# A hybrid decoder layer with experts: late adaLN vectors summed on VectorE and spread by DMA, output projection by token tile and column half

**Profiler page.** How to read it: one execution, slowest core, us unless ns; L and a number is a source line. 1 busy time by engine, 2 the same in 40 slices (tenths; PEclk the granted TensorE clock), 3 DMA queues, 4 the chain that set the end, 5 groups by cost and what they waited for, 6 DMA issues and landing times.

```text
span 1214.2 us, 13953 instructions
## 1 busy us (share of the span) xinstructions
PE 1108.7 (91%) x5493; PEld 516.6 (43%) x5493; DVE 317.1 (26%) x782; ACT 179.7 (15%) x379; POOL 20.9 (2%) x33
## 2 busy tenths in 40 slices
PE   3999899989999999999999999999999999989996
PEld 0788788543444443333333333333333333333332
DVE  1545574443122112121111111111121111111113
ACT  2214752241001001100100010001000100010002
POOL 1012000000000000000000000000000000000000
PEclk9999999999999999999999999999999999999998
DMA  9996343888999999999999999999999999999994
GB/s 352 345 343 222 116 141 129 311 332 352 426 425 425 426 426 426 428 425 428 425 427 426 426 427 425 426 429 425 426 426 426 425 427 426 426 427 426 426 426 185
DMA packets 70576, 461.10 MB, mean 380 GB/s; under 512 B 5706, under 2 KB 30706, under 8 KB 36661
## 3 DMA queue, kind: packets, MB, share of 16 engines
q1 hardware_dynamic: 67488, 456.16, 91.8%
q10 hardware_dynamic: 3061, 4.58, 1.2%
HBM read 459.68 MB, written 1.05 MB: 379 GB/s over the span
## 4 chain that ended last, share of the span: by engine, by line
DMA 47%; PE 46%; DVE 3%; ACT 1%; issue 1%; SPq 0%; DVEq 0%
DMA ring<-in_w_e 45%; PE ps L664 14%; PE ps L420 10%; PE ps L690 9%; PE ps L624 3%; PE ps L604 2%; PE ps L539 2%; DMA ring<-in_w_ada 2%; PE ps L617 1%; PE ps L679 1%; PE ps L508 1%; PE ps L418 1%; ACT z_p L1265 1%; PE ps L675 0%; PE ps L516 0%
## 5 line engine op out<-in xcount | busy, mean ns | idle before, releaser
L664 PE MATMUL ps<-ring,z_attn 128*64 128x512 f32 x2048 | 461.9, 596 | 61.7 <-DMA ring<-in_w_e 59.7
L664 PEld LDWEIGHTS ps<-ring,z_attn 128*64 128x64 f32 x2048 | 152.1, 136 | 352.5 <-issue 223.3
L690 PE MATMUL ps<-ring,z_q 128*64 128x512 f32 x1024 | 226.8, 594 | 2.7
L420 PE MATMUL ps<-z_h,ring 128*128 128x256 f32 x672 | 147.4, 380 | 1.1 <-DVE z_h L753 1.1
L690 PEld LDWEIGHTS ps<-ring,z_q 128*64 128x64 f32 x1024 | 84.6, 137 | 122.8 <-issue 114.9
L420 PEld LDWEIGHTS ps<-z_h,ring 128*128 128x128 f32 x672 | 126.7, 190 | 19.7 <-DVE mod_a L748 1.3
L1421 ACT ACTIVATE z_attn<-z_attn 128x512 f32<-128x512 f32 x32 | 20.2, 630 | 762.2 <-DVE z_attn L1131 762.2
L1131 DVE TENSOR_SCALAR z_attn<-ps 128x512 f32<-128x512 f32 x32 | 22.1, 691 | 424.0 <-PE ps L664 424.0
L1143 DVE COPY z_q<-ps 128x512 f32<-128x512 f32 x32 | 22.1, 692 | 207.4 <-PE ps L690 207.4
L624 PE MATMUL ps<-z_q 64*128 64x512 f32 x264 | 65.6, 615 | 0.8 <-DVE z_q L1143 0.8
L604 PE MATMUL ps<-z_h,z_t 128*64 128x512 f32 x264 | 62.5, 592 | 0.0
(11 more groups left out here) (246 smaller groups left out, 624.4 us busy)
## 6 DMA issues: line engine op xcount, KB each, us to landing
ring<-in_w_e SPq DMA_DIRECT2D x192, 2048.0 KB, 33.3
ring<-in_w_ada SPq DMA_DIRECT2D x24, 1024.0 KB, 7.0
ring<-in_w_in SPq DMA_DIRECT2D x22, 1024.0 KB, 11.9
ring<-in_w_out SPq DMA_DIRECT2D x4, 1024.0 KB, 4.9
z_attn<-in_x ACTq DMA_DIRECT2D x1, 1024.0 KB, 5.1
z_gate<-in_x ACTq DMA_DIRECT2D x1, 1024.0 KB
out<-z_lru ACTq DMA_DIRECT2D x2, 512.0 KB, 2.6
z_lru<-in_b_e ACTq DMA_DIRECT2D x3, 256.0 KB, 8.8
```

What stands on the lines that cost most here:

```text
L420: mm = pe.matmul(dst, w[:, k, i * P:(i + 1) * P], h_t[:, k, :], start=(k == 0), stop=(k == KT - 1))
L664: mm = pe.matmul(ps[64 * c:64 * (c + 1), 4 + b, :], hsel[:, k % 4, k // 4, :], w[:, b * D + 512 * c:b * D + 512 * (c + 1)], start=False, s ...
L690: mm = pe.matmul(ps[64 * c:64 * (c + 1), 6, :], act_t[:, k % 4, k // 4, :], w[:, (k % 2) * D + 512 * c:(k % 2) * D + 512 * (c + 1)], start ...
```

**Starting point.**

| | before |
|---|---|
| time, median of 3 | 1217.56 us (1216.28 to 1218.93) |
| time of the profiled execution | 1216.0 us |
| its span | 1214.2 us |
| TensorE busy | 1108.7 us (91%) |
| VectorE busy | 317.1 us (26%) |
| ScalarE busy | 179.7 us (15%) |
| DMA | 461.10 MB, mean 380 GB/s |
| granted TensorE clock | 0.997 |
| chain that ended last | DMA 47%, TensorE 46% |

**Reference program.**

```python
mod = (jax.nn.silu(c) @ w_ada[l] + b_ada[l])[:, None, :]
sh1, sc1, gt1, sh2, sc2, gt2 = jnp.split(mod, 6, axis=-1)
h = rms_norm(x, g_pre_mix[l]) * (1.0 + sc1) + sh1
y = hybrid_mixer(h, ...)            # w_in projection, banded attention and RG-LRU, gates, merged @ w_out + b_out
x = x + gt1 * rms_norm(y, g_post_mix[l])
h = rms_norm(x, g_pre_ffn[l]) * (1.0 + sc2) + sh2
y = moe_ffn(h.reshape(B * S, D), ...)   # router, top 4 of 32 experts, clamped SwiGLU, 12.58 MB of weights per expert
x = x + gt2 * rms_norm(y, g_post_ffn[l])
```

**Patch.** The late vectors' chunks are loaded among those of the input projection. VectorE multiplies each chunk row by its element of `silu(c)` and adds it up over 8 rows of 1024 in each partition; TensorE adds the partitions with four products by ones; VectorE adds the bias and the gain. The finished rows are written to memory (`rows_kept`) and read back into all 128 partitions by DMA. TensorE gives ring slots back in order, so the end of a projection chunk waits for the sums of the vector chunks ahead of it. The output projection runs by token tile and column half, the norms work on halves of 512 columns, the second norm's gain is multiplied in ahead of its root, and the routing is done by token tile, tile 0 among the products of the last quarter. The eight products of constants ahead of the first gather are gone.

```diff
+G1, SH2, SC2, GT2 = range(4)
+PLAN = ("LX0 G10 LX1 G11 G12 LX2 G13 LX3 SH20 SH21 QC0 SH22 SH23 QC1 SC20 QC2 SC21 SC22 QC3 SC23 KC VC GATES0 "
+        "LY0 LY1 LY2 GATES1 LY3 GL0 GL1 GL2 GL3 GT20 GA0 GT21 GA1 GT22 GA2 GT23 GA3 WO0 WO1 WO2 WO3").split()
...
+                if n in VECTOR_CHUNKS:
+                    v, i = divmod(VECTOR_CHUNKS.index(n), 4)
+                    load(n, slot.rearrange("p (k n) -> p k n", k=2), w_ada2[i, :, :, D * (2 + v):D * (3 + v)])
+                elif n in GATES:
...
+            def slots_back(n):
+                count = 1
+                while n - count in VECTOR_CHUNKS:
+                    count += 1
+                if count > 1:
+                    pe.wait_ge(vector_used, VECTOR_CHUNKS.index(n - 1) + 1)
+                return count
...
+                    if i == 1 and k == KT - 1:
+                        back = slots_back(n)
...
+                    mm.then_inc(chunk_used, back)
+            def vector_row(v):
+                pe.wait_ge(vector_used, 4 * v + 4)
+                if v == GT2:
+                    pe.wait_ge(prob_t_done, HEADS)
+                for c in range(4):
+                    mm = pe.matmul(ps[32 * c:32 * (c + 1), ROW_BANK[v], ROW_AT[v]:ROW_AT[v] + 256], ones[:, 0:32],
+                                   vector_sum[v][:, 256 * c:256 * (c + 1)], start=True, stop=True, tile_position=(0, 32 * c))
+                mm.then_inc(row_ps, 1)
...
+            vector_row(G1)
+            vector_row(SH2)
+            vector_row(SC2)
...
+            vector_row(GT2)
             pe.wait_ge(gate_in, 2 * KT)
             pe.wait_ge(attn_done, KT)
             pe.wait_ge(bias_split, 4)
             for q in range(4):
                 pe.matmul(ps[:, q, :], ones_b[0:96, :], b_out_parts[:, 512 * (q % 2):512 * (q % 2 + 1)], start=True, stop=False)
-            for i, n in enumerate(WO):
-                wait_chunk(pe, n)
+            def w_out_step(q, k):
+                n = WO[k // 2]
+                t, c = divmod(q, 2)
+                if q == 0:
+                    if k % 2 == 0:
+                        wait_chunk(pe, n)
+                    pe.wait_ge(merged, k + 1)
                 w = ring[:, n % RING, :].rearrange("p (k n) -> p k n", k=2)
+                mm = pe.matmul(ps[:, q, :], attn[:, k, t * P:(t + 1) * P], w[:, k % 2, 512 * c:512 * (c + 1)],
+                               start=False, stop=(k == KT - 1))
+                if q < 3 and k == KT - 1:
+                    mm.then_inc(y_ps, 1)
+                if q == 3 and k % 2:
+                    mm.then_inc(chunk_used, 1)
+            def turn_h2(t, c):
+                pe.wait_ge(h2_done, 2 * t + c + 1)
+                if t == 1:
+                    pe.wait_ge(h2_t_act, c + 1)
+                for f in range(4):
+                    mm = pe.transpose(ps[:, 4 + c, f * P:(f + 1) * P], h2[:, t, (4 * c + f) * P:(4 * c + f + 1) * P], ident[:, :])
+                mm.then_inc(h2_t_ps, 1)
+            def route(t, c):
+                pe.wait_ge(h2_t_act, 2 * t + c + 1)
+                for k in range(4 * c, 4 * c + 4):
+                    mm = pe.matmul(ps[:, t, 0:EXPERTS], h2_t[:, k, t * P:(t + 1) * P], w_rt[:, k, :], start=(k == 0),
+                                   stop=(k == KT - 1))
+                if c == 1:
+                    mm.then_inc(logits_ps, 1)
+            for q in range(3):
+                for k in range(KT):
+                    w_out_step(q, k)
+            for k in range(KT):
+                w_out_step(3, k)
+                if k == 2:
+                    turn_h2(0, 0)
+                    turn_h2(0, 1)
+                if k == 5:
+                    route(0, 0)
+                    route(0, 1)
+            turn_h2(1, 0)
+            turn_h2(1, 1)
+            pe.wait_ge(hit_done, 1)
+            pe.matmul(ps[:, 6, 0:EXPERTS], before[:, :], hit_b[:, 0, :], start=True, stop=True).then_inc(rank_ps, 1)
+            route(1, 0)
+            route(1, 1)
+            def gather_tile(t):
+                for c in range(2):
+                    mm = pe.matmul(ps[64 * c:64 * (c + 1), 7, :], pick[:, t, :], h2[:, t, 512 * c:512 * (c + 1)],
+                                   start=(t == 0), stop=(t == TT - 1), tile_position=(0, 64 * c))
+                return mm
+            pe.wait_ge(picked, 1)
+            gather_tile(0)
+            pe.wait_ge(hit_done, 2)
+            pe.matmul(ps[:, 6, EXPERTS:2 * EXPERTS], ones_b[:, :], hit_b[:, 0, :], start=True, stop=False)
+            pe.matmul(ps[:, 6, EXPERTS:2 * EXPERTS], before[:, :], hit_b[:, 1, :], start=False, stop=True)
+            pe.matmul(ps[:, 6, 2 * EXPERTS:3 * EXPERTS], ones_b[:, :], hit_b[:, 0, :], start=True, stop=False)
+            pe.matmul(ps[:, 6, 2 * EXPERTS:3 * EXPERTS], ones_b[:, :], hit_b[:, 1, :], start=False,
+                      stop=True).then_inc(rank_ps, 1)
+            pe.wait_ge(zero_set, 1)
+            for bank in range(4):
+                mm = pe.matmul(ps[:, bank, :], zero_row[:, 0:P], zero_row[:, :], start=True, stop=False,
+                               skip_group_check=True, tile_position=(32, 0))
+            mm.then_inc(combined, 1)
+            pe.wait_ge(picked, 2)
+            gather_tile(1).then_inc(gathered, 1)
...
+            def vector_part(v, part):
+                n = ADA_B[v][part]
+                wait_chunk(dve, n)
+                w = ring[:, n % RING, :].rearrange("p (k n) -> p k n", k=2)
+                acc = vector_sum[v]
+                for k in range(2):
+                    kt = 2 * part + k
+                    if kt == 0:
+                        ins = dve.tensor_scalar(acc, w[:, k, :], silu_c[:, kt:kt + 1], None, ALU.mult)
+                    else:
+                        if k:
+                            then()
+                        else:
+                            dve.wait_ge(vector_used, 4 * v + part)
+                        ins = dve.scalar_tensor_tensor(acc, w[:, k, :], silu_c[:, kt:kt + 1], acc, ALU.mult, ALU.add)
+                    if k:
+                        ins.then_inc(vector_used, 1)
+                    else:
+                        step(ins)
...
+            early = [(v, part) for v in (G1, SH2, SC2) for part in range(4)]
+            def vector_parts(up_to):
+                while early and ADA_B[early[0][0]][early[0][1]] < up_to:
+                    vector_part(*early.pop(0))
             for c in range(4):
+                vector_parts(LX[c + 1] if c < 3 else QC[0])
                 conv(c)
             for c in range(5):
+                vector_parts(([*QC, KC, VC])[c + 1])
...
+                if n in (3, 5):
+                    vector_part(GT2, 2 + (n - 3) // 2)
...
+            def y_gained(t, c):
+                dve.wait_ge(y_sq, 2 * t + c + 1)
+                if c == 0:
+                    add_eps(4 * t)
+                step(dve.tensor_tensor(h2[:, t, cols_of[c]], ps[:, 2 * t + c, :], g1_bc[:, cols_of[c]], ALU.mult))
+            def residual(t):
+                inverse(8 + t, 2 * t + 1)
+                for c in range(2):
+                    dve.scalar_tensor_tensor(x1[:, t, cols_of[c]], h2[:, t, cols_of[c]], norms[:, 8 + t:9 + t],
+                                             x1[:, t, cols_of[c]], ALU.mult, ALU.add).then_inc(x1_done, 1)
+            def second_norm(t):
+                for c in range(2):
+                    dve.wait_ge(x1_done, 2 * t + c + 1)
+                    step(dve.tensor_tensor(h2[:, t, cols_of[c]], x1[:, t, cols_of[c]], gsc_bc[:, cols_of[c]], ALU.mult))
+                    if c == 0:
+                        dve.wait_ge(x1_sq, 2 * t + 1)
+                        add_eps(4 * t + 2)
+                inverse(10 + t, 2 * t + 2)
+                for c in range(2):
+                    dve.scalar_tensor_tensor(h2[:, t, cols_of[c]], h2[:, t, cols_of[c]], norms[:, 10 + t:11 + t],
+                                             sh2_bc[:, cols_of[c]], ALU.mult, ALU.add).then_inc(h2_done, 1)
...
+            bias_rest(0, 1)
+            dve.wait_ge(x_again, 16 * 4)
+            dve.wait_ge(g1_spread, 16)
+            y_gained(0, 0)
+            bias_rest(1, 2)
+            y_gained(0, 1)
+            residual(0)
+            dve.wait_ge(gsc_spread, 16)
+            dve.wait_ge(sh2_spread, 16)
+            second_norm(0)
+            bias_rest(2, 2)
+            y_gained(1, 0)
+            y_gained(1, 1)
+            residual(1)
+            second_norm(1)
+            step(pick_bias(slice(0, 1)))
+            top_experts(0)
+            rank_tile(0)
+            dve.wait_ge(rank_ps, 1)
+            pick_tile(0, slice(0, 1)).then_inc(picked, 1)
+            top_experts(1)
+            dve.wait_ge(rank_ps, 2)
+            rank_tile(1)
             then()
-            step(dve.tensor_tensor(match[:, :, 0:2, :], match[:, :, 0:2, :], match[:, :, 2:4, :], ALU.add))
-            then()
-            step(dve.tensor_tensor(hit[:, :, :], match[:, :, 0, :], match[:, :, 1, :], ALU.add))
-            then()
```

(198 more changed lines are left out.)

207 lines of the change are left out of this document (74 added, 133 removed).

**Estimate beforehand.** The experts were taken as bound by their weight stream, so only expert 0's earlier start counted: terms of -7.5 us and likeliest 3.5 us more overlap gave -11 us, 1206.5 us, range 1201 to 1213.

**Effect.** Run time went up by 0.85%.

The changed kernel took 1227.44 us (median of 4 runs, 1225.97 to 1229.9) beside 1217.88 us for the kernel before: a ratio of 1.0085 (95% interval 1.007 to 1.0101), slower by 10 us where 11 us less had been forecast.

The account below looks back on a forecast made before the run.

Parts of the forecast that it names:

- Its frame: Experts: bound by their weight stream, 29.8 us of loading against 26.5 us on TensorE; the gain is expert 0's earlier start.
- the sum ahead of expert 0: Before expert 0: -7 - 3.5 - 5 + 3 + 1.5 + 2 + 1.5 = -7.5 us, likeliest 3.5 us more, -11 us.
- norm and transpose of token tile 0 move under the products of tile 1: Projection's end to expert 0, 26.5 us: with shorter norm steps and no wait for the third spread, 5 us off.
- the rows and spreads gone: Before and inside the output projection: vector rows removed from TensorE, -7 us, and spreads, -3.5 us.
- 3 us of tile 0's products: Output projection: tile 0's transposes and routing enter it, +3 us.
- 2 us of waiting for the last gates: Output projection: about 2 us of products wait for the last gates, which the vector rows used to cover.
- likeliest 3.5 us more: Before expert 0: overlap of tile 0 beyond the 5 us taken, a further gain of likeliest 3.5 us.
- 1.5 us for the row's trip through memory: Before the first gathered rows: ScalarE waits for a row to reach memory before reading them, +1.5 us.
- I charge 1.5 us of stalls on TensorE: VectorE sums, 29 us of them between 35 and 104 us: they fit, nearly full, stalling TensorE by 1.5 us.
- The strongest way to a slower kernel: First 104 us: VectorE falls behind, TensorE waits some 16 us for it, giving 1222 us; slower had chance 0.05.

**Why the prediction was wrong.**

The forecast was 1206.5 us; the kernel took 1227.44 us. Its frame held in the main: the experts are bound by their weight stream (424 GB/s after, 422 before), and nearly all of the 10.2 us between the profiled spans are set before expert 0 has run its first stage or after the last expert. What was wrong is, first of all, the sum ahead of expert 0. From the 11 us less of the forecast to the 10.2 us more of the profiled spans it is 21.2 us: 7.0 us in the gate projections, 5.0 us from there to the end of the output projection, 4.4 us from there to expert 0, 2.05 us in expert 0, which was to stay as it was, 2.6 us at the end and 0.2 us in between.

**The main cause.** The time that the vector rows and spreads gave back on TensorE was lost to TensorE standing idle and then running at half clock. Tile 0's norm was to run under tile 1's products. In ScalarE's order it stood behind casts of the expert bias. The bias landed at 240.4 us, and the casts then needed two rounds with VectorE; tile 0's second square came at 250.06 us, though its input was there about 8 us earlier, and TensorE waited some 5 us for the transposes. The loads took nearly as long in the kernel before (10.7 us from the first issue to the first cast, 11.8 us in the changed kernel). There, however, they were issued at 220.3 us, when the gates were done, under 7 us of vector rows, and had landed 6 us into a projection at whose end alone the norm came. With the rows gone they landed 12.5 us into the projection, and the norm of tile 0 was wanted in its middle. The clock was at 0.50 from 270 us into expert 0. Moving the bias casts behind tile 0's norm took 7.0 us off the changed kernel (1220.4 us). Filling TensorE's waits with products of constants, which kept the clock at 1.00, took 10.9 us off (1216.59 us), some 6.5 us of it by the clock and 2.5 us at the kernel's end. Both together gave 1212.2 us, 0.58% below the kernel before.

**The step that failed: "norm and transpose of token tile 0 move under the products of tile 1".** They moved only in part: TensorE ran out of products some 5 us before tile 0 was normed. From the end of the gate projections to the end of the output projection the forecast had 5.5 us less (the rows and spreads gone, 3 us of tile 0's products and 2 us of waiting for the last gates added); it was 0.5 us less, 38.5 us against 39.0 us. With the bias casts moved it is 6.9 us less, 32.1 us: the mechanism was right, the order on ScalarE undid it. The forecast followed the new norm steps and did not ask what else stood in ScalarE's queue.

**What the sum had no term for: the clock.** From the end of the output projection to expert 0 the forecast had 7 us less (5 us and "likeliest 3.5 us more", against 1.5 us for the row's trip through memory). It was 2.6 us less, 23.9 us against 26.5 us, and with the clock kept at 1.00 it was 6.8 us less, 19.7 us. The removed vector rows and the removed eight products of constants also kept TensorE at work through the norms and the routing. Without them it did nothing for 5 us, and again while tile 1's norm ran, and its clock fell to the lower level of 1.2 GHz. The routing products of tile 1 took 3.45 us where they take 1.81 us at 2.4 GHz, and expert 0's first stage 16.00 us against 13.96 us before (14.79 us in another kernel with the same work, at the same clock from 270 to 290 us). The Trainium skill, "TensorE: Matmul & The Clock Gate", Part 1, says that "the default state is throttled, and activity releases the throttle"; the traces agree, 0.50 without the filling products and 1.00 with them. TensorE work removed from under another engine's chain was no gain in itself here. No run puts back the vector rows or the eight products alone, so how much each of them kept the clock up is not shown.

**Mis-sized: "I charge 1.5 us of stalls on TensorE" for the sums.** The gate projections ended 8.45 us later. With the sums cut to 64 columns they ended 4.1 us earlier than in the changed kernel, so the sums cost 4.1 us. VectorE was at 9.49 of 10 us from 70 to 80 us, one sum took 1284 ns where at most 1226 ns were assumed, from a row of another operation, and the late sums stood behind the gates of the chunk before, ahead of TensorE's last products of two chunks. Another 1.4 us are the row products, which the sum left out, and about 3 us came with a clock below 1.00 at 30 to 40 us and at 140 to 150 us; what brought it down there is open, and at the second place it stayed at 1.00 in the kernel with the bias casts moved.

**The waits that the forecast did name.** For the last gates 2 us were charged; with the bias casts moved, the first product of the projection came 2.0 us after the gate projections ended. The 3 us for tile 0's transposes and routing were 2.6 us at full clock. The 1.5 us for the row's trip through memory cost nothing: its read-back was issued at 280.1 us, and ScalarE took up the gathered rows at 283.26 us, as soon as TensorE had them. The strongest way to a slower kernel that was named, VectorE falling behind by 104 us with TensorE waiting 16 us for it, was the right kind of wait and a quarter of the size: 2.6 us by 108 us, and 1.5 us in the last two gate chunks.

**Outside the change: 2.6 us at the end.** TensorE stood still for 1.8 us among the last eight products. With 84 tiny products added in the first microseconds, which moved no work, this was gone and the kernel took 1223.98 us; expert 0 started no earlier (289.33 us against 288.79 us).

**What to carry to other kernels.**

Before work is taken off TensorE, look at what else fills its waits: if its next work sits behind another engine's chain, the freed time is idle time, and the granted clock tells what that costs afterwards. When a norm is to run under products, follow the whole queue of each engine that it uses, above all the steps that wait for a load issued into a saturated weight stream. And a difference of two or three microseconds at the very end, behind a loop, should be tried with shifted code before it is given to the change.

**What the runs showed of the hardware.**

- The granted clock fell after TensorE had done nothing from 266 to 270 us in the changed kernel, and then stayed at 0.50 from 270 to 290 us, where TensorE had 8.32 and 7.04 us of busy time in the two windows of 10 us; these small products with waits between them did not bring it back. It was at 1.00 again by 300 us, under expert 0's products.
- A bias of 768 KB in three loads, put on ScalarE's queue while the weight stream ran on another, landed 10.95 us after the issue of the last of them (median of the three loads 10.0 us; 8.8 us in the kernel before). A row read back into 128 partitions (512 KB) took 11.4 us from issue to landing at 227 us, beside the weight stream, and 3.4 us at 280 us, where nothing else was under way. The Trainium skill, "Trainium Kernel Development and Optimization", section Key Constraints, says that loads issued by different engines run on the same 16 DMA engines and interleave; these landing times agree.
- TensorE stood still for 1.6 to 2.0 us in the same place behind a loop in all three kernels with one length of its program, and in none of those with another.
